# A transformer layer in one kernel: row constants set piecewise, merge operands prepared inside the attention, a routing plan laid out over partitions

### What is the reference?

```python
z = h @ w_in                                   # h = rms_norm(x)
y_a = forgetting_attention(q, k, v, log_f)     # 8 heads of 64, causal; s = q k * scale + c[q] - c[k]
y_b = multiscale_pool(z[..., OFF_P:OFF_U], w_pool, s_pool)
y_c = spatial_gating(gelu(z[..., OFF_U:OFF_G]), g_sgu, w_sgu, b_sgu)
gates = sigmoid(z[..., OFF_G:].reshape(B, S, 3, 1024) + b_gate)
merged = sum(gates[:, :, i] * (y_i @ w_branch[i]) for i, y_i in enumerate((y_a, y_b, y_c)))
x = x + merged @ w_out
# h2 = rms_norm(x): best of 4 groups, best 2 of its 8 experts for each token;
# the (token, expert) pairs are sorted by expert into blocks
x = x + sum over the two experts of gate * ((silu(h2 @ w1[e]) * (h2 @ w3[e])) @ w2[e])
```

### What does the change do?

- Projection: the product of the last pooling chunk is issued after the first chunk of the next tile instead of before it.
- Attention: VectorE sets the constant rows of the first buffer in four pieces of 512 columns, two of them between steps of the sweep; GpSimd sets those of the second buffer. The waits of the loads and of TensorE are for the pieces.
- Merge: tiles for the first columns of branches 1 and 2 share memory with attention buffers of even heads. They and two tiles of weights are loaded during the last head; the first weight tile is split by GpSimd and the two branch tiles by ScalarE and VectorE at the attention's end. The merge takes the branches in the order 1, 2, 0, and its loads are reordered.
- Output projection: ScalarE and VectorE, instead of GpSimd, split the first two tiles of the merged rows.
- Routing: the masks of the four groups are made in one instruction each; the plan is computed with one block per partition and turned into rows by four float32 matmuls.

```diff
-                if k >= 1:
+                if 1 <= k < GROUPS * NCH:
...
+                    if s == 0 and isinstance(g, int):
+                        pool_product(GROUPS * NCH - 1)
...
+        early = [ahead["y_hi"][0], ahead["y_hi"][1], ahead["y_lo"][0], ahead["y_lo"][1]]
+        q_a, q_b, k_a, k_b = ([e, sb(n, [P, S], F32R)] for n, e in zip(("q_a1", "q_b1", "k_a1", "k_b1"), early))
...
+            pool.wait_ge(edges_set[0], 4 * NCH + 1)
+            pool.memset(k_a[1][HD:KA, :].bitcast(F32), 0.0).then_inc(edges_set[1], 1)
...
+            pool.memset(v_one[1][:, :, 2 * HD:2 * HD + 1].bitcast(F32), 1.0).then_inc(edges_set[1], 1)
+            pool.wait_ge(edges_set[1], 5)
...
+            pool.wait_ge(ahead["w_loaded"][0], 16)
+            pool.tensor_tensor(ahead["w_hi"][0][:, :, :], ahead["raw"][0][:, :, :],
+                               ones_col[:, 0:1, None].broadcast_to([P, N_BR * BR_K, P]), ALU.mult).then_inc(ahead["w_split_hi"], 1)
+            pool.wait_ge(ahead["w_split_hi"], 1)
+            pool.tensor_tensor(ahead["w_lo"][0][:, :, :], ahead["raw"][0][:, :, :], ahead["w_hi"][0][:, :, :],
+                               ALU.subtract).then_inc(ahead["w_split"], 1)
...
-                    sp.wait_ge(edges_set[b], 4)
+                    sp.wait_ge(edges_set[b], 4 * c + 1 if h == 0 else 1)
...
+                if t == STEPS - PER_HEAD + 2:
+                    sp.wait_ge(scored, STEPS - PER_HEAD)
+                    for j in range(2):
+                        sp.dma_start(ahead["y_lo"][j][:, :].bitcast(F32).rearrange("p (k s) -> p k s", k=BR_K),
+                                     scratch["y"][ORDER[j]].rearrange("k p s -> p k s")[:, :, 0:CH]).then_inc(ahead["y_loaded"][j], 16)
+                    w_view = w_branch.rearrange("o b (k p) n -> p (o b k) n", p=P)
+                    for b in range(2):
+                        sp.dma_start(ahead["raw"][b][:, :, :], w_view[:, :, b * P:(b + 1) * P]).then_inc(ahead["w_loaded"][b], 16)
...
+                    if h == 0:
+                        pe.wait_ge(edges_set[0], 4 * (i // TPC + 1))
...
+                if t == 0:
+                    pe.wait_ge(frames_set, 4)
...
+                if t == 0:
+                    pe.wait_ge(edges_set[0], 4 * NCH + 1)
...
-            pe.wait_ge(frames_set, 4)
-            pe.wait_ge(edges_set[0], 5)
+            pe.wait_ge(frames_set, 2)
...
+                if t == STEPS:
+                    for j in range(2):
+                        act.wait_ge(ahead["y_loaded"][j], 16)
+                        nc.scalar.copy(ahead["y_hi"][j][:, :], ahead["y_lo"][j][:, :].bitcast(F32)).then_inc(ahead["y_high"], 1)
...
-            for b in range(2):
-                dve.memset(q_a[b][HD:KA, :].bitcast(F32), 0.0).then_inc(edges_set[b], 1)
-                dve.memset(k_a[b][HD:KA, :].bitcast(F32), 0.0).then_inc(edges_set[b], 1)
-                if b == 0:
+            def edges(c):
+
+                cols = slice(c * CH, (c + 1) * CH)
+                dve.memset(k_a[0][HD:KA, cols].bitcast(F32), 0.0).then_inc(edges_set[0], 1)
+                dve.memset(q_a[0][HD:KA, cols].bitcast(F32), 0.0).then_inc(edges_set[0], 1)
+                dve.wait_ge(edges_set[0], 4 * c + 2)
+                dve.memset(q_a[0][HD:HD + 2, cols].bitcast(F32), 1.0).then_inc(edges_set[0], 1)
+                dve.memset(k_a[0][ROW_M:KA, cols].bitcast(F32), -1.0).then_inc(edges_set[0], 1)
+
+            edges(0)
+            dve.tensor_copy(ident_r[:, :], ident[:, :]).then_inc(frames_set, 1)
+            dve.wait_ge(consts, 4)
+            dve.tensor_copy(mask[:, :], mask_f[:, :]).then_inc(frames_set, 1)
+            edges(1)
+
+            def rest_of_frames(step):
+
+                if step == 0:
                     dve.memset(least_r[:, :, :].bitcast(F32), 0.0).then_inc(frames_set, 1)
-                dve.wait_ge(edges_set[b], 2)
-                dve.memset(q_a[b][HD:HD + 2, :].bitcast(F32), 1.0).then_inc(edges_set[b], 1)
-                dve.memset(k_a[b][ROW_M:KA, :].bitcast(F32), -1.0).then_inc(edges_set[b], 1)
-                dve.memset(v_one[b][:, :, 2 * HD:2 * HD + 1].bitcast(F32), 1.0).then_inc(edges_set[b], 1)
-                if b == 0:
-                    dve.tensor_copy(ident_r[:, :], ident[:, :]).then_inc(frames_set, 1)
-                    dve.wait_ge(consts, 4)
-                    dve.tensor_copy(mask[:, :], mask_f[:, :]).then_inc(frames_set, 1)
+                    edges(2)
+                if step == 1:
+                    edges(3)
+                if step == 2:
+                    dve.memset(v_one[0][:, :, 2 * HD:2 * HD + 1].bitcast(F32), 1.0).then_inc(edges_set[0], 1)
...
+                rest_of_frames(t + LEAD)
...
+                    if n == CHUNKS - 1 and t == last_step(n) + 7:
+                        for j in range(2):
+                            dve.wait_ge(ahead["y_high"], j + 1)
+                            dve.tensor_tensor(ahead["y_lo"][j][:, :], ahead["y_lo"][j][:, :].bitcast(F32), ahead["y_hi"][j][:, :],
+                                              ALU.subtract).then_inc(ahead["y_low"], 1)
...
+ORDER = (1, 2, 0)
...
+            tiles = [[sb(f"{kind}{s}_{b}", [P, BR_K * CH], F32R) if s or not b else ahead[kind][b - 1] for b in range(N_BR)] for s in range(3)]
+            return [[t[:, :].rearrange("p (k s) -> p k s", k=BR_K) for t in of_slot] for of_slot in tiles]
...
-            load_w(0, 0, 0)
             load_y(0, 0)
-            load_y(0, 1)
-            load_w(0, 1, 1)
-            load_y(0, 2)
-            load_y(1, 0)
             load_step_gates(0, 0, 0, 0)
             load_y(1, 1)
+            load_step_gates(1, 1, 1, 0)
             load_y(1, 2)
-            load_step_gates(1, 1, 1, 0)
+            load_w(0, 2, 0)
+            load_y(1, 0)
             load_step_gates(2, 0, 0, 1)
-            load_y(2, 0)
+            load_w(0, 3, 1)
+            load_y(2, 1)
             load_step_gates(3, 1, 1, 1)
-            load_w(0, 2, 0)
-            load_w(0, 3, 1)
             store_step(0, 0, 0, 0)
             store_step(1, 1, 1, 0)
-            load_y(2, 1)
+            load_y(2, 2)
             store_step(2, 0, 0, 1)
             load_gates(0, 2, 0)
             store_step(3, 1, 1, 1)
             load_gates(0, 2, 1)
-            load_y(2, 2)
+            load_y(2, 0)
...
-            split(0, 0)
...
-                        if b == 0:
+                    for j, b in enumerate(ORDER):
+                        if j == 0:
                             pe.wait_ge(w_split, u + 1)
                         if n >= 2:
-                            pe.wait_ge(gated, (n - 2) * N_BR + b + 1)
-                        pe.wait_ge(y_low, c * N_BR + b + 1)
-                        products(c, u, u * N_BR + b, b)
+                            pe.wait_ge(gated, (n - 2) * N_BR + j + 1)
+                        pe.wait_ge(y_low, c * N_BR + j + 1)
+                        products(c, u, u * N_BR + j, b)
 
             def features(half, i):
...
-            split(0, 0)
-            split(1, 1)
...
+            for b in range(2):
+                act.wait_ge(m_loaded[b], 16)
+                nc.scalar.copy(m_hi[b][:, :, :], m_raw[b][:, :, :]).then_inc(m_high, 1)
...
+            for b in range(2):
+                dve.wait_ge(m_high, b + 1)
+                dve.tensor_tensor(m_lo[b][:, :, :], m_raw[b][:, :, :], m_hi[b][:, :, :], ALU.subtract).then_inc(m_low, 1)
...
-            for g in range(N_GROUP):
-                step(dve.tensor_tensor(masked[:, :, g, :], lexp[:, :, g, :], g_one[:, :, g:g + 1].broadcast_to([P, NT, PER_GROUP]), ALU.mult))
+            grid = [P, NT, N_GROUP, PER_GROUP]
+            step(dve.tensor_tensor(masked[:, :, :, :], lexp, g_one[:, :, :, None].broadcast_to(grid), ALU.mult))
...
-
-            dve.wait_ge(consts, 13)
+                step(dve.tensor_tensor(onehot[c][:, :, :].rearrange("p t (g e) -> p t g e", g=N_GROUP), one[c][:, :, None, :].broadcast_to(grid),
+                                       g_one[:, :, :, None].broadcast_to(grid), ALU.mult))
...
-            step(dve.tensor_tensor(cmp[:, :, :], index_block[:, :, :].broadcast_to([P, TABLE, N_EXP]), ends[:, None, :].broadcast_to([P, TABLE, N_EXP]), ALU.is_ge))
-            step(dve.tensor_reduce(expert[:, :, :], cmp[:, :, :], AX.X, ALU.add))
+            for j in range(2):
+                step(dve.tensor_scalar(passed[:, j, :], ends[:, :], block_of[:, j:j + 1], None, ALU.is_le))
+            step(dve.tensor_reduce(expert[:, :, :], passed[:, :, :], AX.X, ALU.add))
             ex = expert[:, :, :].rearrange("p b a -> p (b a)")
             step(dve.tensor_scalar(ex, ex, float(N_EXP - 1), None, ALU.min))
-            step(dve.tensor_copy(plan[:, 0, :], ex))
-            step(dve.memset(fresh[:, 0:1], 1.0))
-            step(dve.tensor_tensor(fresh[:, 1:TABLE], ex[:, 1:TABLE], ex[:, 0:TABLE - 1], ALU.not_equal))
-            step(dve.tensor_tensor_scan(runs[:, :], fresh[:, :], zeros_b[:, :], 1.0, ALU.add, ALU.add))
-
```

(92 more changed lines are left out.)

56 lines of the change are left out of this document (32 added, 24 removed).

### What did one profiled run look like?

The page is one execution under the profiler, slowest core; times in us unless marked ns, Lnnn a source line. Parts: engine busy times, 40 slices in busy tenths (PEclk is TensorE's granted clock), DMA queues, the critical chain, the costliest instruction groups (busy, mean ns, idle before and its releaser), DMA issues. The chain is left out here.

```text
span 2775.0 us, 37513 instructions
## 1 busy us (share of the span) xinstructions
PE 2554.7 (92%) x11978; PEld 2065.2 (74%) x11978; DVE 1489.5 (54%) x1860; ACT 1052.3 (38%) x1402; POOL 984.8 (35%) x562
## 2 busy tenths in 40 slices
PE   7999998999999999969999995999799849999995
PEld 5888876888888888847777764888588737777784
DVE  6379954442000000057777775775434488888894
ACT  6234311211111111137777672000121137887884
POOL 2211121111112211127777783433233134344453
PEclk9999999999999999969999997999899869999998
DMA  6233321111222222143333317776544259897883
GB/s 190 76 108 111 110 75 59 35 57 50 71 72 72 76 71 72 57 98 97 94 89 101 100 33 225 201 213 182 155 175 151 106 211 336 292 302 251 299 278 89
DMA packets 240178, 377.29 MB, mean 136 GB/s; under 512 B 23488, under 2 KB 140224, under 8 KB 231904
## 3 DMA queue, kind: packets, MB, share of 16 engines
q1 hardware_dynamic: 223168, 331.13, 36.5%
q0 software_dynamic: 13536, 41.96, 5.9%
q10 hardware_dynamic: 3392, 3.15, 0.5%
HBM read 315.15 MB, written 112.39 MB: 154 GB/s over the span
## 5 line engine op out<-in xcount | busy, mean ns | idle before, releaser
L363 PE MATMUL p_main<-hT_hi,p_w_hi 128*128 128x512 f32 x1504 | 596.3, 396 | 0.0
L363 PE MATMUL p_main<-hT_hi,p_w_lo 128*128 128x512 f32 x1504 | 586.6, 390 | 0.0
L363 PE MATMUL p_main<-hT_lo,p_w_hi 128*128 128x512 f32 x1504 | 586.2, 390 | 0.0
L98 POOL TENSOR_TENSOR p_w_hi<-p_w_raw,ones_col 128x1024 fp32r<-128x1024 f32 x49 | 94.9, 1937 | 904.1 <-PE p_main L363 710.5
L1031 POOL TENSOR_TENSOR at_p_lo<-at_probs,at_p_hi 128x1024 fp32r<-128x1024 f32 (+1 forms) x160 | 347.9, 2187 | 130.6 <-ACT at_p_hi L1204 130.4
L363 PEld LDWEIGHTS p_main<-hT_lo,p_w_hi 128*128 128x128 f32 x1504 | 283.1, 188 | 61.1 <-issue 3.9
L363 PEld LDWEIGHTS p_main<-hT_hi,p_w_hi 128*128 128x128 f32 x1504 | 283.0, 188 | 61.2 <-issue 3.9
L363 PEld LDWEIGHTS p_main<-hT_hi,p_w_lo 128*128 128x128 f32 x1504 | 282.8, 188 | 59.6
L916 DVE COPY p_gate_bias_now<-p_gate_bias 128x1 f32 (+1 forms) x24 | 3.6, 153 | 470.4 <-ACT p_arena L686 470.4
L1242 DVE TENSOR_REDUCE at_least<-at_a 128x1 f32<-128x512 f32 (+2 forms) x320 | 181.0, 604 | 114.2 <-PE at_a L1112 94.5
L2348 DVE TENSOR_TENSOR ex_in_lo<-ex_raw_in,ex_in_hi 128x1024 fp32r<-128x1024 f32 x184 | 216.9, 1222 | 44.8 <-ACT ex_in_hi L2277 44.6
(11 more groups left out here) (293 smaller groups left out, 5000.1 us busy)
## 6 DMA issues: line engine op xcount, KB each, us to landing
ex_raw_in<-in_w_dram SPq DMA_DIRECT2D x92, 1024.0 KB
ex_raw_out<-in_w_dram SPq DMA_DIRECT2D x46, 1024.0 KB
p_w_raw<-in_w_in_dram SPq DMA_DIRECT2D x49, 512.0 KB, 4.6
branch_gates<-p_arena SPq DMA_DIRECT2D x96, 256.0 KB, 2.1
me_gate<-branch_gates SPq DMA_DIRECT2D x32, 768.0 KB, 7.3
me_w_raw<-in_w_branch_dram SPq DMA_DIRECT2D x16, 768.0 KB, 9.7
me_y_lo<-branch_out SPq DMA_DIRECT2D x12, 1024.0 KB, 10.1
p_arena<-in_x_dram SPq DMA_DIRECT2D x16, 512.0 KB, 3.9
```

The costliest lines, as they stand in the source:

```text
L98: pool.tensor_tensor(hi[:, :, :], raw[:, :, :], ones_col[:, 0:1, None].broadcast_to([P, KD, P]), ALU.mult).then_inc(weights["split_hi"], 1)
L363: m = nc.tensor.matmul(main[c][:, :], w[b][:, k, :], h[:, k, cols], start=(n == 0), stop=(n == 3 * KD - 1))
```

### What were the times without the change?

| what | value |
|---|---|
| time, median of 3 runs | 2771.97 us (2766.55 to 2772.44) |
| the profiled execution: time, span | 2776.76 us, 2775.0 us |
| TensorE matmuls busy | 2554.7 us (92%) |
| TensorE weight loads busy | 2065.2 us (74%) |
| VectorE busy | 1489.5 us (54%) |
| ScalarE busy | 1052.3 us (38%) |
| GpSimd busy | 984.8 us (35%) |
| DMA moved | 377.29 MB, mean 136 GB/s |

### Faster or slower?

The edit saved 1.2% of the run time.

The changed kernel took 2739.11 us (median of 4, 2736.11 to 2741.68), the kernel before 2772.2 us (median of 4 measured with it); the ratio is 0.9881, 95% interval 0.9858 to 0.9904. The profiled execution took 2736.11 us with a span of 2734.3 us. It lies 3.0 us under its median, the profiled one of before 4.6 us over its own, so the two traces differ by 40.7 us where the medians differ by 33.1.

What follows compares the result with a forecast made beforehand. TensorE, busy for most of the span, was taken to set the end, with gains only in its waits between stages. Terms 5 + 8 + 11 + 4 + 5 = 33 us, from 2772 to 2739 us, range 2724 to 2754.

Steps and rivals of the forecast that it cites:

- The pooling product: Projection and attention: the last pooling product, moved behind the next chunk, wins back 5 us of its wait, probably 6.9 us.
- The attention's start: First sweep: quarter-width constant rows start TensorE some 12 us earlier; the other quarters delay VectorE's reductions; net 8 us.
- The merge: Merge start: branches 1 and 2 split beforehand, first product near 1678 us, then a wait for branch 0; gain 11 us.
- splits competing at the attention's tail: Attention's end: early splits compete with the last normalization, costing a microsecond or two, included in the merge's 11 us.
- The output projection: Output projection's start: the 14.0 us wait is mostly loading; dividing the first splits among faster engines saves 4 us.
- The routing: Before the slot products: about sixteen small steps and a TensorE trip replace 9.5 us of VectorE work; with joined one-hots 5 us.
- The strongest way named for a slower time: Attention: early splits delay the last normalization, scattered memsets stall the lead; gains and some 10 us lost, 2782 us; slower 0.02.

### Why the time came out as forecast, and where the steps did not

The time fell by 33 us because TensorE, which is busy for over nine tenths of the span, stands still less between the stages: its listed waits add up to 192.2 us in the trace before and to 154.8 after, 37.4 less. Its matmuls are also busy for 3.8 us less in this pair, since fewer of them run at half clock, but that is not shown to come from the change: the busy time was 2549.7 to 2556.0 us over the six other kernels measured, and 2554.6 in the fastest of them.

No single part makes the gain. With the merge part alone the kernel took 0.9967 (0.9950 to 0.9984) of the time before, 9 us less; with everything but the merge's early loads and splits it took 0.9908 (0.9872 to 0.9943), 25 us less; with all, 0.9881 (0.9858 to 0.9904). The attention's start, the output projection and the routing were not timed one by one, but their stretches repeat. In the six traces that have these three changes the way from the last projection product to the first sweep took 9.1 to 9.6 us, the output products 219.4 to 220.3 and the routing 29.0 to 29.7; in the two that lack them it was 16.6 and 17.2, 223.9 and 224.4, and 34.5 twice.

That the forecast of 2739 us met a median of 2739.11 is partly luck. In the pair of traces, of the kernel before and of the changed one, the five terms that were added up to 33 us measured 42.1; a cost that had no term took 3.0 back, the stretches of the experts and the end gave 1.6, and the pair, 40.7 us apart, lies 7.6 beyond the medians.

- **The pooling product (forecast 5 us, measured 8.2).** Moving one product behind the next chunk was to win back most of its wait. Mechanism right, size too small: the term counted the idle time alone. The wait fell by 5.4 us. With only this move undone, the wait of 6.9 us was back and the granted clock showed 0.54 and 0.89 in the two stretches of 6 us from 458 us on, at its end and behind it, where the changed kernel has 1.00; the stretch from the first pooling product to the next stage's first transpose took 7.3 us longer than in a kernel with the move whose clock had also fallen at the first pooling product, and in the pair of traces it was 8.3 us longer before than after.
- **The attention's start (forecast 8 us net, measured 7.6).** The net was nearly right, but not by the two steps given. TensorE's first sweep was to come 12 us earlier and came 7: the load of the sums is issued at once, but 9.2 us of wait remain (the meeting of the engines, then 4.6 us from issue to product). The three other quarters of the constant rows, set between VectorE's reductions, were to cost some of that in the lead, which ran 31.4 us before and 30.8 after: two waits of 2.7 us behind the pieces stand where one of 5.3 us had stood behind the second buffer's memsets, and those memsets are on GpSimd now.
- **The merge (forecast 11 us net, measured 15.1).** The picture was right: start at once, do the products of two branches, then wait for branch 0, here 2.31 us. The term was too small. The idle time ahead of the merge fell by 11.7 us and the products shortened by 3.4, as their own waits went from 6.4 to 3.2 us. With the early work undone and the new order of branches and loads kept, these waits were 2.5 us and the products took 266.9 us, 4.6 less than before: that gain goes with the order, to which the prediction gave no term. With either the weights or the branches alone loaded late the products took 264.6 to 264.9 us, with no wait over 0.9 us, and the clock climbed to 1.00. In the changed kernel it fell again around the wait for branch 0 (0.82 and 0.75 in two stretches of 4 us); the wait alone is not shown to be the cause, since waits of 2.5 and 2.6 us left it at 1.00 in the kernel before.
- **A cost that was not forecast: the last head.** The prediction allowed a microsecond or two for splits competing at the attention's tail; that was there (VectorE's two subtractions took 7.8 us beside GpSimd's split, 5.2 where GpSimd had no split to do, and the last normalization began 1.5 us later). It did not see that four loads issued together hold up SyncE's queue. A small store's issue took 5.03 us instead of 0.51, the load of the row sums left 8 us late, VectorE stood still for it, and the rest of the attention took 439.5 to 439.8 us in the three kernels with this burst, against 436.1 to 436.8 in the five without it. Spreading the same loads over the head gave 436.7 us.
- **So the merge part is worth about 9 to 12 us,** not the 15 that its own stretches show: 15.1 less 3.0 in the traces, 9.1 (4.4 to 13.9) timed alone.
- **The output projection (forecast 4 us, measured 3.3).** Size nearly right, the step wrong. Faster engines for the first splits were to shorten the wait for the first product; it grew from 14.0 to 15.1 us, and in the trace ScalarE copies two merged tiles ahead of the first weights. The gain lies behind it: the second merged tile, split by GpSimd before, no longer comes late, which had cost a wait of 2.1 us and, behind it, more products at half clock (22 of the first hundred, 9 now). The output products took 4.4 us less.
- **The routing (forecast 5 us, measured 7.9).** Steps right, size too small. The plan went from 9.5 to 4.0 us of VectorE's time ahead of the slot products, 5.5 less, and the joined masks shortened the wait for the first routing product from 12.0 to 10.3 us. The other 0.7 us lie ahead of that wait, at the end of the output projection. Then 0.7 us was lost on the way to the first expert product.
- **The strongest way named for a slower time,** that early splits and scattered memsets eat the gains, does not hold: of its two causes the tail cost 1.5 us and the memsets nothing that shows in the lead.

Not settled: what makes up the 7.6 us between the pair of traces and the medians. The expert products, whose code is the same in all eight kernels, took 460.4 to 469.0 us, and what makes them vary stays open; they account for 3.4 us of this pair. The first pooling product's wait of 3.2 us is in every kernel; behind it the granted clock fell (to 0.56 to 0.83 in the stretch of its product) in six of the eight traces but not in those of the changed kernel and of the one before. This shifts a trace by up to 2.7 us, though not this pair against each other.

### What carries over to other kernels?

At a stage boundary of a kernel bound by TensorE, list every operand of the first product: a wait names only the last to come, and here either one late brought back 8 to 10 us of idle time. Price a wait with the half-clock products behind it (7 us for 5.4 us of idle time), and an early load with the queue that it shares: place it between the small transfers that the current stage lives on, not in one burst ahead of them. When a forecast total is met, check its terms by stage before trusting its reasons.

### What did the runs show of the hardware?

- In each of the three kernels with the wait of 6.9 us, TensorE's granted clock was 0.50 in the 3 us from 462 to 465 us, at or just behind the end of the wait. That is the lower of its two levels, 1.2 GHz (half of 2.4): a 128x512 product then took 0.63 us in the records instead of 0.39. After a wait of 3.2 us it fell in some executions of the same code and not in others. The Trainium skill, "TensorE: Matmul & The Clock Gate", section "What's actually happening", states that the transition point varies; the traces agree, as behind one and the same wait the clock fell or did not, which shifts the stretch by up to 2.7 us.
- VectorE's subtraction of two SBUF tiles of 128x2048 took 2.29 us alone and 3.9 us (7.76 for two) beside GpSimd's split, which itself went from 2.75 to 4.81 us. The Trainium skill, "GPSIMD Engine Reference", section "1. Specifications", lists the SBUF interfaces as shared with VectorE, with contention for instructions of two SBUF inputs; the rows agree. The rows look like taking turns: the first subtraction ended after 3.0 us, the split 2.6 us behind it, and the second subtraction 2.1 us behind the split, each about its time alone. A busy time can hold such waiting.
- Four loads of 3.5 MB in all (two of 1024 KB, two of 768), issued within 6 us, made the next small store on the same queue take 5.03 us to issue, while the DMA engines moved 341 GB/s in that stretch of 10 us. With two of the four issued together, that store took at most 1.69 us.
